# Scales and two weights made at the heads' end, the output stage's first tile split by group, and the first value matrix in quarters

## The chip, the cores and the metric

The kernel runs on one core of one Trainium2 chip. The metric is device time in microseconds of one execution; it is given as the median of the runs. Granted clock means the share of full speed that TensorE was given: 1.00 is 2.4 GHz and 0.50 is 1.2 GHz.

## What is computed

Two layers of a decoder are run for one prompt of 1040 tokens (16 learned ones in front) and for 8 short samples of 4 tokens. Layer 0 is stick-breaking attention beside a pooling mixer. Layer 1 is an mLSTM with 4 heads of width 512, in chunks of 128 tokens. The change touches the heads of layer 1 and the stage behind them:

```
v = einsum(xm, w_v)                         # value matrix of a head
num = w_inter * (q @ C) + s @ v             # numerator of a chunk
den = w_inter * (q @ n) + sum(s)
h = num / max(|den|, exp(-m))
C, n = decay * C + k'v, decay * n + sum k'  # state of a head, an output too
hn = (h - mean(h)) * rsqrt(var(h) + eps)    # over each head's 512 columns
out = (hn * g + skip * ca) * silu(z)
y = rmsnorm(h_res + out @ w_out)            # w_out is 2048 x 1024
```

## The kernel before

The program is a row of stages with a barrier of all engines between two of them. Each stage writes out what every engine does, in order, and hands work over by semaphores that count. An engine that waits holds up all that stands behind the wait in its own list. Matrix products are made in three parts, since each factor is kept as a rounded high half and the remainder as a low half: ScalarE rounds (a Copy into another tile), VectorE subtracts, TensorE multiplies high by high, high by low and low by high.

`heads` (from L1689) handles head after head, `e` from 0 to 3. For each it makes values for nine token tiles (`value_tile`, the 48 sample and learned tokens first, then eight tiles of 128), then keys and queries, and then eight chunks. In each chunk TensorE makes scores, turns keys, and updates the states; ScalarE rounds; VectorE weighs, adds into the states and takes the moments of the numerators (`moments`, L2346). GpSimd loads and stores the sample states `Cs`, 1 MB each, in two buffers. Before the first head, ScalarE rounds the whole value matrix and the whole key matrix (`high_wv(0)`, `high_wk(0)`, L2159), and VectorE makes their low halves (`low_w`, L2369), ahead of the first input pieces. For the next head these matrices are made within the chunk loop, behind chunks 4 and 6 (L2186, L2417).

SyncE's list ends with `load_ahead` (L1810), which loads the output stage's first inputs and the first 6 of the 16 weight blocks of `w_out` into room of its own, and `store_last` (L1821), which stores the last head's states, numerators and, behind them, the normaliser: four `out_n_p` stores of 128 single words each, `out_n_s`, and the samples' numerators.

`odd_output` (L2430) is the last stage. VectorE first makes the scales of all tiles from `den` and `mv` (`scales`, L2622; ScalarE takes the root between). For each of nine token tiles `i`, ScalarE normalises the numerator group by group (`normalise`, L2571: four groups of 512 columns, one for each head), TensorE transposes it (`turn`, L2522), VectorE multiplies and adds (`gate`, L2635), ScalarE rounds (`high_output`), VectorE subtracts (`low_output`), and TensorE multiplies by `w_out` in two halves of 512 columns (`project`). For tile 0 the 16 weight blocks are split into halves as well (`high_weights`, `low_weights`), and `project_first` goes block by block. The order around the change is written by hand: tile 0 is normalised, turned and gated in all four groups, then four weight blocks are split, then the low halves of all four groups are made, then the other weights. One signal covers the four groups of a `turn`. ScalarE and SyncE wait in `heads_stored` (L2464) for every store of the heads before `woh` or `wo_b` are written, as these lie over the heads' tiles. SyncE then loads blocks 6 to 15 in pairs, and behind them the numerator, `a` and `b` of tile 1.

Of the kernel before, what the change touches and what calls it, by code (L numbers as in the profile page):

```python
# [1688 lines left out]
def heads(nc, d, const, cols, metaw, decay8, gate_dram, x_dram, ca_dram, num_dram, a_dram, b_dram, mv, den, mid_at, xr, w, first, ahead, ahead_in, tail):  # L1689
# [5 lines left out]
    with ExitStack() as ctx:  # L1695
# [52 lines left out]
        vec = s.sem("vec")  # L1748
# [21 lines left out]
        def _(sp):  # L1770
# [39 lines left out]
            def load_ahead():  # L1810
                num, a, bv, wo = ahead
# [9 lines left out]
            def store_last():  # L1821
                e, cc = HC - 1, slice(DH * (HC - 1), DH * HC)
                new = d["out_C_s"].rearrange("l b h (k p) c -> (l b) h p k c", p=P)
                for b in range(LAST, B + 1):
# [7 lines left out]
                with nc.allow_non_contiguous_dma(reason="512 words"):  # L1832
                    for m in range(KH):
                        sp.dma_start(d["out_n_p"].rearrange("l b h (k p o) -> (l b h) p k o", p=P, o=1)[e, :, m],
                                     nall[:, m, NT - 1:NT]).then_inc(last_out, 16)
                sp.dma_start(d["out_n_s"].rearrange("l b h c -> (l b) (h c)")[:, cc], nrow[:, :]).then_inc(last_out, 16)
# [55 lines left out]
        def _(pe):  # L1892
# [5 lines left out]
            def value_tile(e, n):  # L1898
                i = order[n]
                rows, c = rows_at(i)  # L1900
                if n == 0:
                    pe.wait_ge(wlv, e + 1)
                    if e >= 1:
                        pe.wait_ge(parts_done, e)
                elif n == 1 and e >= 1:
                    pe.wait_ge(den_done, e)
# [3 lines left out]
                for k in range(KH):  # L1910
                    last = three(ps[0:rows, 7 - n % 2, :], xh[:, k, c], xl[:, k, c], wh[:, 0, k, :], wl[:, 0, k, :], k == 0, k == KH - 1)
# [154 lines left out]
        def _(act):  # L2066
# [21 lines left out]

            def high_wv(e):
                act.wait_ge(wv_in, 16 * (e + 1))  # L2090
                if e >= 1:
                    act.wait_ge(p_full, NJ * e)
# [66 lines left out]
            high_wv(0)  # L2159
            high_wk(0)  # L2160
            for e in range(HC):
                high_x(e, 0)
                high_x(e, 1)
                for n in range(NV):
# [14 lines left out]
                for c in range(1, NT):  # L2179
# [5 lines left out]
                    if e + 1 < HC:  # L2185
                        if c == 4:  # L2186
                            high_wk(e + 1)
                        elif c == 6:
                            high_wv(e + 1)
                act.wait_ge(parts_full, e + 1)  # L2190
                act.activation(t1[:, :], ps[:, 7, :], ACT.Copy).then_inc(parts_done, 1)

        @block.vector
        def _(dve):
# [171 lines left out]

            dve.memset(den[:, :, :], 1.0)
            dve.memset(mv[:, :, :, :], 0.0)
            low_w(0, whv, wlv, 0)  # L2369
# [60 lines left out]
def odd_output(nc, d, const, cols, mv, den, h_dram, num_dram, a_dram, b_dram, mid_at, ahead, ahead_in, tail):  # L2430

    with ExitStack() as ctx:
# [50 lines left out]
        def _(sp):  # L2483
            def load(i):
                j, (rows, c) = i % 2, rows_at(i)
                if i >= 2:
                    sp.wait_ge(t_full, i - 1)
# [309 lines left out]
```

## Time and profile before

| | |
|---|---|
| median of 3 runs | 2216.98 us (2215.8 to 2218.66) |
| the profiled execution's own time | 2218.28 us |
| its span, first to last instruction | 2216.6 us |
| mean granted clock | 0.952 |
| busy: TensorE, its weight loads, VectorE, ScalarE, GpSimd | 90%, 74%, 51%, 30%, 5% |
| moved by transfers | 282.67 MB, 128 GB/s on the mean |

In a timeline a row gives the start, the time taken, the engine, the line, the operation with its tiles, and the count of instructions merged into it. PE is TensorE's matmul, PEld its weight load, DVE is VectorE, ACT ScalarE, POOL GpSimd and SPq SyncE's queue of transfers. In brackets stands how long the engine had been idle, and what ended that. The profile page's shares are means over stages with different limits.

### The profile page before, as it was taken

How to read it: one execution, taken by the hardware profiler on the slowest of the kernel's cores; microseconds unless marked ns; L12 is line 12 of the kernel's file. 1: busy time of each engine (PE TensorE's matmuls, PEld its weight loads, DVE VectorE, ACT ScalarE, POOL GpSimd, SP SyncE). 2: the span in 40 equal slices, each digit the busy share in tenths (PEclk: the TensorE clock that was granted, in tenths of full speed). 3: DMA queues.
4: the chain of work that ended last, by engine and by line, in shares of the span. 5: the costliest groups of instructions: out<-in, count | busy, mean ns of one | idle time of the engine just before them, and what ended most of it. 6: DMA issues, size and time to landing. Idle time of an engine off the chain costs nothing. (4 is left out here: it accounts for less than half of the span.)

```text
span 2216.6 us, 28438 instructions
## 1 busy us (share of the span) xinstructions
PE 1998.7 (90%) x11425; PEld 1641.9 (74%) x11425; DVE 1121.5 (51%) x1816; ACT 674.0 (30%) x1184; POOL 118.7 (5%) x195
## 2 busy tenths in 40 slices
PE   5999998788767989999998899899999999968998
PEld 4999986555434869999998775595596577647885
DVE  5241114888333436444443458656855855774441
ACT  4211112777222223322222322321231232252221
POOL 0000000000220000000000001101200110100000
PEclk9999998999887999999999979999998999979999
DMA  4112113100774225756683325524533533665641
GB/s 154 39 42 60 48 40 114 42 1 1 241 256 161 79 47 118 125 129 162 124 206 124 119 76 209 175 87 179 203 128 123 209 129 133 251 232 170 192 139 34
DMA packets 174631, 282.67 MB, mean 128 GB/s; under 512 B 15667, under 2 KB 110711, under 8 KB 173386
## 3 DMA queue, kind: packets, MB, share of 16 engines
q1 hardware_dynamic: 146517, 179.54, 29.0%
q0 software_dynamic: 27840, 100.80, 12.5%
q8 instruction: 91, 1.49, 0.3%
q10 hardware_dynamic: 144, 0.52, 0.1%
q14 instruction: 39, 0.32, 0.1%
HBM read 185.70 MB, written 95.31 MB: 127 GB/s over the span
## 5 line engine op out<-in xcount | busy, mean ns | idle before, releaser
L1443 PE MATMUL pre_ps<-x_xh,pre_wh 128*128 128x358 f32 (+1 forms) x792 | 259.9, 328 | 6.7 <-DVE pre_wl L1565 6.7
L1444 PE MATMUL pre_ps<-norm_xl,pre_wh 128*128 128x358 f32 (+1 forms) x792 | 258.2, 326 | 0.0
L1445 PE MATMUL pre_ps<-x_xh,pre_wl 128*128 128x358 f32 (+1 forms) x792 | 257.6, 325 | 0.0
L426 PE MATMUL proj_ps<-x_xe,proj_wh 128*128 128x368 f32 x480 | 161.0, 335 | 4.8 <-DVE proj_wl L539 4.8
L428 PE MATMUL proj_ps<-x_xe,proj_wl 128*128 128x368 f32 x480 | 159.4, 332 | 0.0
L427 PE MATMUL proj_ps<-lo_xl,proj_wh 128*128 128x368 f32 x480 | 159.1, 331 | 0.0
L1443 PEld LDWEIGHTS pre_ps<-x_xh,pre_wh 128*128 128x128 f32 x792 | 149.3, 189 | 8.2 <-DVE pre_wl L1565 7.2
L1445 PEld LDWEIGHTS pre_ps<-x_xh,pre_wl 128*128 128x128 f32 x792 | 149.4, 189 | 0.0
L1444 PEld LDWEIGHTS pre_ps<-norm_xl,pre_wh 128*128 128x128 f32 x792 | 149.4, 189 | 0.0
L539 DVE TENSOR_TENSOR proj_wl<-all_w,proj_wh 128x1024 fp32r<-128x1024 f32 x24 | 29.2, 1225 | 193.0 <-ACT proj_wh L501 193.0
L1895 PE MATMUL head_ps<-head_cl,head_wh 128*128 128x358 f32 (+1 forms) x384 | 125.2, 326 | 0.0
L1894 PE MATMUL head_ps<-head_ch,head_wh 128*128 128x358 f32 (+1 forms) x384 | 125.0, 325 | 0.0
L1896 PE MATMUL head_ps<-head_ch,head_wl 128*128 128x358 f32 (+1 forms) x384 | 124.9, 325 | 0.0
L2034 PE MATMUL head_ps<-head_C,head_q 128*128 128x512 f32 x224 | 117.2, 605 | 0.0
L2318 DVE SCALAR_TENSOR_TENSOR head_Cs<-head_Cs,head_ub,head_ps 128x512 f32<-128x512 f32 x128 | 93.8, 747 | 41.9 <-PE head_ps L1988 41.9
L2542 PE MATMUL post_ps<-post_woh,post_oh 128*128 128x512 f32 (+1 forms) x256 | 102.2, 399 | 6.2 <-DVE post_ol L2654 6.2
L1988 PE MATMUL head_ps<-head_vs,head_kb 128*128 128x512 f32 x128 | 96.5, 761 | 6.2 <-DVE head_Cs L2318 6.2
L790 DVE TENSOR_TENSOR_SCAN attn_rest<-attn_neg 16x16 f32<-16x16 f32 (+8 forms) x72 | 89.9, 1248 | 22.6 <-ACT attn_neg L748 21.9
L2544 PE MATMUL post_ps<-post_woh,post_ol 128*128 128x512 f32 (+1 forms) x256 | 101.2, 395 | 0.0
L426 PEld LDWEIGHTS proj_ps<-x_xe,proj_wh 128*128 128x128 f32 x480 | 90.8, 189 | 5.2 <-DVE proj_wl L539 5.0
L427 PEld LDWEIGHTS proj_ps<-lo_xl,proj_wh 128*128 128x128 f32 x480 | 90.7, 189 | 0.0
L428 PEld LDWEIGHTS proj_ps<-x_xe,proj_wl 128*128 128x128 f32 x480 | 90.7, 189 | 0.0
(412 smaller groups left out, 4222.6 us busy)
## 6 DMA issues: line engine op xcount, KB each, us to landing
head_Cs<-in_state_C POOLq DMA_DIRECT2D x32, 1024.0 KB, 5.7
out_C_s<-head_Cs POOLq DMA_DIRECT2D x31, 1024.0 KB, 4.7
x_xnT<-in_cache_sb_k SPq DMA_DIRECT2D x64, 256.0 KB, 3.2
all_w<-in_w_in_c SPq DMA_DIRECT2D x32, 512.0 KB, 9.5
all_w<-in_w_in_a SPq DMA_DIRECT2D x24, 512.0 KB, 3.9
paged_vp<-in_cache_sb_v POOLq DMA_DIRECT2D x48, 256.0 KB, 3.9
x_dram<-low_low SPq DMA_DIRECT2D x16, 536.0 KB, 8.7
ca_dram<-low_low SPq DMA_DIRECT2D x16, 536.0 KB, 9.3
```

The costliest lines, as they stand in the source:

```text
L426: pe.matmul(out, wh[:, t % 2, k, :], xh[:, k, c0:c1], start=(k == 0), stop=False)
L427: pe.matmul(out, wh[:, t % 2, k, :], xl[:, k, c0:c1], start=False, stop=False)
L428: last = pe.matmul(out, wl[:, t % 2, k, :], xh[:, k, c0:c1], start=False, stop=(k == KD - 1))
L1443: pe.matmul(out, wh[:, t % 2, k, :], xh[:, k, c0:c1], start=(k == 0), stop=False)
L1444: pe.matmul(out, wh[:, t % 2, k, :], xl[:, k, c0:c1], start=False, stop=False)
L1445: last = pe.matmul(out, wl[:, t % 2, k, :], xh[:, k, c0:c1], start=False, stop=(k == KD - 1))
L1894: pe.matmul(out, ah, bh, start=start, stop=False)
L1895: pe.matmul(out, ah, bl, start=False, stop=False)
L1896: return pe.matmul(out, al, bh, start=False, stop=stop)
L2034: last = pe.matmul(ps[:, 4, :], q[:, k, seq(c)], C[:, k, :], start=(k == 0), stop=(k == KH - 1))
L2542: pe.matmul(out, high, woh[:, k, c], start=(k == 0), stop=False)
L2544: last = pe.matmul(out, low, woh[:, k, c], start=False, stop=(k == KI - 1))
```

## The change

In `heads`, the first head's value matrix is rounded and subtracted in four quarters behind the first input piece, and `value_tile` waits for each quarter; the key matrix follows behind the second input piece. `load_ahead` brings 4 weight blocks instead of 6, and blocks 0 and 1 are split in the last head behind chunk 4, their high halves into the room of the two that are no longer brought. The normaliser's stores go ahead of the last states' in `store_last`. `scales` and the root run at the end of `heads`, in place, in columns of `cols` that are no longer needed. In `odd_output`, a `turn` signals each group, gating and low halves go group by group, tile 0's groups and the weights are interleaved, block 0 and 1 need no wait, tile 1 is turned behind block 13 of `project_first`, and tile 1's outputs are made before tile 0's result is added. SyncE loads blocks 4 to 11, then numerator, `a` and `b` of tile 1, then blocks 12 to 15.

```diff
 def heads(...):   # SyncE
             def store_last():
                 new = d["out_C_s"].rearrange("l b h (k p) c -> (l b) h p k c", p=P)
+                sp.wait_ge(n_done, HC)
+                    for m in range(KH):
+                        sp.dma_start(d["out_n_p"]...[e, :, m], nall[:, m, NT - 1:NT]).then_inc(last_out, 16)
+                sp.wait_ge(small_done, HC)
+                sp.dma_start(d["out_n_s"]...[:, cc], nrow[:, :]).then_inc(last_out, 16)
                 for b in range(LAST, B + 1):
...
                 sp.dma_start(d["out_C_p"]...[e], C[:, :, :]).then_inc(last_out, 16)
-                    for m in range(KH):
-                        sp.dma_start(d["out_n_p"]...)
-                sp.dma_start(d["out_n_s"]...)
                 sp.wait_ge(fold_done, HC)
 # TensorE
             def value_tile(e, n):
-                if n == 0:
-                    pe.wait_ge(wlv, e + 1)
-                    if e >= 1:
-                        pe.wait_ge(parts_done, e)
+                if n == 0 and e >= 1:
+                    pe.wait_ge(wlv, e)
+                    pe.wait_ge(parts_done, e)
...
                 for k in range(KH):
+                    if n == 0 and e == 0:
+                        pe.wait_ge(wlv0, k + 1)
 # ScalarE
+            def high_first():
+                act.wait_ge(wv_in, 16)
+                for k in range(KH):
+                    act.activation(wh[:, 0, k, :], w[:, 0, k, :], ACT.Copy).then_inc(whv0, 1)
+            def high_outputs_ahead():
+                act.wait_ge(ahead_in[3], 16)
+                for k in range(HA_K):
+                    act.activation(ahead[5][:, k, :], ahead[3][:, k, :], ACT.Copy).then_inc(ahead_high, 1)
-            high_wv(0)
-            high_wk(0)
             for e in range(HC):
                 high_x(e, 0)
+                if e == 0:
+                    high_first()
                 high_x(e, 1)
+                if e == 0:
+                    high_wk(0)
...
+                    elif c == 4:
+                        high_outputs_ahead()
                 act.wait_ge(parts_full, e + 1)
                 act.activation(t1[:, :], ps[:, 7, :], ACT.Copy).then_inc(parts_done, 1)
+            act.wait_ge(var_done, 1)
+            act.activation(r2, r2, ACT.Sqrt).then_inc(root_done, 1)
 # VectorE
+            def low_outputs_ahead():
+                for k in range(HA_K):
+                    dve.wait_ge(ahead_high, k + 1)
+                    dve.tensor_tensor(ahead[4][:, k, :], ahead[3][:, k, :], ahead[5][:, k, :].bitcast(F32), ALU.subtract)
-            low_w(0, whv, wlv, 0)
-            low_w(1, whk, wlk, 0)
                 if e == 0:
                     low_x(e, 0)
+                    for k in range(KH):
+                        dve.wait_ge(whv0, k + 1)
+                        dve.tensor_tensor(wl[:, 0, k, :], w[:, 0, k, :], wh[:, 0, k, :].bitcast(F32), ALU.subtract).then_inc(wlv0, 1)
                     low_x(e, 1)
+                    low_w(1, whk, wlk, 0)
...
+                    elif c == 4:
+                        low_outputs_ahead()
                 denominators(e)
             folded(HC - 1)
-WA_K = 6
+            scales()       # the same nine steps, moved here
+WA_K = 4
+HA_K = 2

 def odd_output(...):   # SyncE
-            load(0)
+            load_rows(0)
             heads_stored(sp)
             for j in range((KI - WA_K) // 2):
                 sp.dma_start(wo_b[:, 2 * j:2 * j + 2, :], src_w[:, k, :]).then_inc(wo_in[j], 16)
-            load(1)
+                if j == 3:
+                    load(1)      # numerator, a and b of tile 1
+            load_rows(1)         # residual rows
 # TensorE
             def turn(i):
-                last.then_inc(t_full, 1)
+                    last.then_inc(t_full, 1)      # each group
             def project_first():
                 for k in range(KI):
-                    pe.wait_ge(wol_done, k + 1)
+                    if k >= HA_K:
+                        pe.wait_ge(wol_done, k - HA_K + 1)
                     pe.wait_ge(ol_done, k // KH + 1)
...
+                    if k == KI - 3:
+                        turn(1)
             project_first()
-            turn(1)
 # ScalarE
-            act.wait_ge(var_done, 1)
-            act.activation(r2[:, :, :], r2[:, :, :], ACT.Sqrt).then_inc(root_done, 1)
-            act.wait_ge(scale_done, 1)
             normalise(0)
-            heads_stored(act)
-            for k in range(KI):
-                high_weights(k)
-                if k == 3:
-                    high_output(0)
+            high_output(0, 0)
+            high_weights(2)      # heads_stored(act) ahead of it
+            high_weights(3)
+            high_output(0, 1)
+            high_weights(4)
+            high_output(0, 2)
+            high_weights(5)
+            high_output(0, 3)
+            for k in range(6, KI):
+                high_weights(k)
 # VectorE
+            def outputs(i):
+                gate(i, 0)
+                for e in range(1, HC):
+                    gate(i, e)
+                    low_output(i, e - 1)
+                low_output(i, HC - 1)
-            scales()
-            gate(0)
-            for k in range(KI):
-                low_weights(k)
-                if k == 3:
-                    low_output(0)
+            gate(0, 0)
+            gate(0, 1)
+            low_output(0, 0)
+            low_weights(2)
+            low_weights(3)
+            gate(0, 2)
+            low_output(0, 1)
+            low_weights(4)
+            gate(0, 3)
+            low_output(0, 2)
+            low_weights(5)
+            low_output(0, 3)
+            for k in range(6, KI):
+                low_weights(k)
+            outputs(1)
             for i in range(NT + 1):
                 add(i, 0)
-                if i < NT:
-                    gate(i + 1)
-                    low_output(i + 1)
+                if 1 <= i < NT:
+                    outputs(i + 1)
```

## Rows read from the trace of the kernel before

**Rows 1.** Timeline of all engines where the heads begin, 1218 to 1227 us.
```profile
1218.32 1.91 ACT L2093 ACTIVATE head_wh<-all_hw 128x2048 fp32r<-128x2048 f32 x1 [8.10 <-PEq L131]
...
1220.26 4.49 DVE L2214 TENSOR_TENSOR head_wl<-all_hw,head_wh 128x2048 fp32r<-128x2048 f32 x2 [1.71 <-ACT head_wh L2093]
1221.94 1.39 ACT L2074 ACTIVATE head_xh<-all_xr 128x192 fp32r<-128x192 f32 x3
...
1225.17 0.63 PE L1894 MATMUL head_ps<-head_wh,head_xh 128*48 128x512 f32 x1 [16.00 <-DVE head_xl L2200]
```

**Rows 2.** Timeline of all engines from the heads' end, 1962 to 1985 us.
```profile
1963.07 0.69 DVE L2364 BATCH_NORM_AGGREGATE all_mv<-head_bn 128x2 f32<-128x6 f32 x9
...
1966.19 1.28 ACT L2603 ACT_TABLE_LOAD   x1 [9.66 <-PEq L131]
...
1967.78 0.23 ACT L2603 ACTIVATE post_r<-post_r 128x36 f32<-128x36 f32 x1 [0.31 <-DVE post_r L2629]
...
1968.92 2.93 ACT L2576 ACTIVATE all_num<-all_num,post_r 128x512 f32<-128x512 f32 x4 [0.90 <-DVE post_r L2633]
...
1969.78 3.68 PE L2529 MATMUL post_ps<-all_const,all_num 128*128 128x128 f32 x16 [9.15 <-ACT all_num L2576]
...
1974.87 3.90 ACT L2590 ACTIVATE post_woh<-all_wo_a 128x1024 fp32r<-128x1024 f32 x4 [3.03 <-DMA num_dram<-head_s_num]
...
1978.89 4.62 DVE L2658 TENSOR_TENSOR post_wol_a<-all_wo_a,post_woh 128x1024 fp32r<-128x1024 f32 x4
...
1984.26 0.77 PE L2554 MATMUL post_ps<-post_woh,post_oh 128*128 128x512 f32 x1 [10.80 <-DVE post_ol L2654]
```

**Rows 3.** Timeline of TensorE between the first two output projections, 2008 to 2018 us.
```profile
2008.79 1.91 PE L2529 MATMUL post_ps<-all_const,post_num 128*128 128x128 f32 x16
...
2016.86 0.79 PE L2542 MATMUL post_ps<-post_woh,post_oh 128*128 128x512 f32 x1 [6.16 <-DVE post_ol L2654]
```

**Rows 4.** Timeline of VectorE in head 0: the moments of chunks 3 to 5.
```profile
1365.75 0.69 DVE L2348 BATCH_NORM_STATS2 head_bn<-head_num 128x6 f32<-128x512 f32 x1
...
1376.73 0.69 DVE L2348 BATCH_NORM_STATS2 head_bn<-head_num 128x6 f32<-128x512 f32 x1
...
1388.62 0.68 DVE L2348 BATCH_NORM_STATS2 head_bn<-head_num 128x6 f32<-128x512 f32 x1
```

**Rows 5.** Timeline of SyncE's queue, 1955 to 1980 us: issues of transfers.
```profile
1960.90 3.36 SPq L1834 DMA_DIRECT2D out_n_p<-head_nall  x4
...
1964.68 0.33 SPq L1838 DMA_DIRECT2D num_dram<-head_s_num  x1
...
1974.78 2.71 SPq L2504 DMA_DIRECT2D post_wo_b<-in_w_out_c  x5
...
1978.55 14.15 SPq L2494 DMA_DIRECT2D post_b<-b_dram  x1
```

**Rows 6.** Tile `head_nall`: landing of its 16 stores, `out_n_p`, behind their issue.
```profile
DMA to landing us min/median/max: 10.9/12.8/15.0
```

**Rows 7.** Windows: length, PE, PEld, DVE, ACT, POOL busy, PEclk, DMA share, GB/s.
```profile
1971.00:1972.00 1.00, 1.00 (x7) 1.00 (x6) 0.00 (x0) 0.84 (x2) 0.00 (x0) 0.50 0.32 29
1979.00:1980.00 1.00, 0.00 (x0) 0.00 (x0) 1.00 (x1) 1.00 (x3) 0.00 (x0) 0.50 1.04 410
1985.00:1989.00 4.00, 4.00 (x11) 3.12 (x10) 4.00 (x5) 4.00 (x5) 0.00 (x0) 0.50 1.03 417
1990.00:2008.00 18.00, 18.00 (x79) 14.62 (x79) 9.54 (x9) 5.20 (x7) 0.00 (x0) 1.00 0.85 274
2013.00:2013.50 0.50, 0.00 (x0) 0.00 (x0) 0.50 (x2) 0.00 (x0) 0.00 (x0) 0.51 1.16 295
```

**Rows 8.** Timeline of TensorE in the last head: the sample states of chunk 3.
```profile
1906.01 1.07 PE L1977 MATMUL head_ps<-head_Cs,head_qm 128*32 128x512 f32 x8 [0.41 <-DMA head_Cs<-in_state_C]
```

**Rows 9.** Transfers issued 1977 to 1980 us: size, median us from issue to landing.
```profile
post_num<-num_dram SPq DMA_DIRECT2D x1, 1024.0 KB, 15.2
...
post_b<-b_dram SPq DMA_DIRECT2D x1, 1024.0 KB, 21.7
```

More of the change, by code:

```diff
@@ L1686, in square, with heads @@
     return d[name].rearrange("l h (k p) c -> (l h) p k c", p=P)[e]
-def heads(nc, d, const, cols, metaw, decay8, gate_dram, x_dram, ca_dram, num_dram, a_dram, b_dram, mv, den, mid_at, xr, w, first, ahead, ahead_in, tail):
+def heads(nc, d, const, cols, metaw, decay8, gate_dram, x_dram, ca_dram, num_dram, a_dram, b_dram, mv, den, mid_at, xr, w, first, ahead, ahead_in, ahead_high, tail):
     QM = KH * XT
@@ L2474, in rows_at, with woh_at @@
             return (P, seq(i)) if i < NT else (NS, slice(0, NS))
+        def woh_at(k):
+            return woh_a[:, k, :] if k < HA_K else woh_b[:, k - HA_K, :]
         def wo_at(k):
-            return ahead[3][:, k, :] if k < WA_K else wo_b[:, k - WA_K, :]
+            return wo_a[:, k, :] if k < WA_K else wo_b[:, k - WA_K, :]
         def wol_at(k):
@@ L2508, in _ @@
                 load(i)
+                load_rows(i)
         @block.gpsimd
@@ L2541, in project @@
                     high, low = oh[i % 2][:, k, 0:rows], ol[i % 2][:, k, 0:rows]
-                    pe.matmul(out, high, woh[:, k, c], start=(k == 0), stop=False)
+                    pe.matmul(out, high, woh_at(k)[:, c], start=(k == 0), stop=False)
                     pe.matmul(out, high, wol_at(k)[:, c], start=False, stop=False)
-                    last = pe.matmul(out, low, woh[:, k, c], start=False, stop=(k == KI - 1))
+                    last = pe.matmul(out, low, woh_at(k)[:, c], start=False, stop=(k == KI - 1))
                 last.then_inc(y_full, 1)
@@ L2553, in project_first @@
                         c = slice(BANK * half, BANK * (half + 1))
-                        pe.matmul(ps[:, 4 + half, :], high, woh[:, k, c], start=(k == 0), stop=False)
+                        pe.matmul(ps[:, 4 + half, :], high, woh_at(k)[:, c], start=(k == 0), stop=False)
                         pe.matmul(ps[:, 4 + half, :], high, wol_at(k)[:, c], start=False, stop=False)
-                        last = pe.matmul(ps[:, 4 + half, :], low, woh[:, k, c], start=False, stop=(k == KI - 1))
+                        last = pe.matmul(ps[:, 4 + half, :], low, woh_at(k)[:, c], start=False, stop=(k == KI - 1))
                         if k == KI - 1:
                             last.then_inc(y_full, 1)
+                    if k == KI - 3:
+                        turn(1)
             turn(0)
             project_first()
-            turn(1)
             for i in range(1, NT + 1):
@@ L2613, in _ @@
                     normalise(i + 1)
-                    high_output(i + 1)
+                    for e in range(HC):
+                        high_output(i + 1, e)
                 squares(i)
@@ L2774, in program @@
                           w, w_in, xr, hw, first)
[L2775 to L2776 removed]
+        heads(nc, d, const, cols, metaw, decay8, gate_dram, x_dram, ca_dram, num_dram, a_dram, b_dram, mv, den, mid_at, xr, hw, first, ahead, ahead_in, ahead_high, tail)
+        odd_output(nc, d, const, cols, h_dram, num_dram, a_dram, b_dram, mid_at, ahead, ahead_in, tail)
 def kernel(**inputs):
```

120 lines of the change are left out of this document (60 added, 60 removed).

## Prediction

> **What bounds the kernel now.** I read the timelines at the three places that the diff touches, engine by engine, then the transfers' landing times, then the granted clock. One core runs the stages in turn, with a barrier between them, so what counts is how long TensorE stands still at each seam. At the start of the heads stage it stands still for 16.00 us, and the last thing it waits for is the low half of the first input, which VectorE makes only behind two whole weight matrices [rows 1]. Between the last head and the output stage it waits 9.15 us for the first normalised group, then 10.80 us for the first low half of the outputs [rows 2]; after the first projection it stands another 6.16 us, until tile 1 has been gated on VectorE [rows 3]. From there to the end TensorE runs without a gap, so time saved ahead of 2016.86 us is saved at the end.
>
> **The head start.** Before, ScalarE begins at 1218.32, rounds the value matrix (1.91 us), the key matrix, and the input (1.39 us for three pieces); VectorE subtracts both matrices in 4.49 us, then the first input piece, and the first matmul runs at 1225.17 [rows 1]. After, ScalarE rounds the 48-token input first, about 0.4 us (1.39 less two 128x512 pieces at about a quarter of 1.91 each), then the first quarter, about 0.5, to 1219.2. VectorE's quarter is a quarter of half of 4.49, 0.56, with overhead 0.68, to 1219.95; a hop of 0.15 gives a first matmul at 1220.1. That is 5.1 us earlier. Each further quarter costs VectorE 0.61, while TensorE takes 1.28 us for the three matmuls of one quarter at the low clock, so it is not starved. The key matrix now sits ahead of the low half of value tile 0 on VectorE: it ends near 1225.4, that low half near 1226.7, and TensorE wants it for tile 2 at 1226.9. Cover of 0.2 us is thin; if it is gone, some 0.3 us come back. I take -5.0 (bounds -5.1 and -4.5).
>
> **Two output weights in the last head.** Added there are two roundings on ScalarE (3.90/4, about 1 us each) and two subtractions on VectorE (4.62/4, about 1.16 each, 2.3 together) [rows 2], behind the moments of chunk 4. Before shows the same thing in heads 0 to 2: the subtraction of a whole matrix at that place, half of 4.49 us [rows 1], makes the step from moments to moments 11.89 us where the chunk before took 10.98 [rows 4]. So of 2.3 us VectorE's waits in the chunk swallow all but 0.9; I take +1.0 (bounds 0.9 and 2.4, the whole of it). ScalarE's part is in the same row's price. The two weights leave the output stage.
>
> **The stores of the normaliser.** SyncE now issues four out_n_p stores and out_n_s before the last state stores instead of behind out_C_p. At the end of the queue this shortens SyncE by 3.36 us and a little more [rows 5]. But the four go out just behind the load of the first numerator, in chunk 2 of the last head, among the state loads. What such a store does is seen at the end: each takes 10.9 to 15.0 us to land [rows 6]; behind them the next load crawls at 29 GB/s where 410 is usual [rows 7], and the last small store, issued at 1964.68, still holds the weights' issue at 1974.78 [rows 5]. Nothing behind them on SyncE is urgent before the last chunk, but on the shared engines the state loads are: the load for chunk 3 already comes 0.41 us late [rows 8]. Below, the cost is nothing, if that load is through and the next has slack; above, about 8 us, the length of the crawl. No row shows both together. I take +2.5, nearer to nothing, as only one load is in the air with no slack.
>
> **Scales ahead of the barrier.** Before, the stage's end is set by SyncE: its last issue ends at 1965.01 and the output stage begins at 1966.19, so 1.18 us go to the barrier. VectorE was done with the moments near 1963.8 and then computed the scales from 1966.2 to 1968.9 [rows 2, 5]. After, SyncE ends near 1962.8 (the last store can go when the fold is added, before 1962.4, as a statistics pass of 0.69 us stands between that and 1963.07), VectorE goes on from 1963.85 with the same 2.7 us to 1966.5, and the barrier makes it 1967.7; ScalarE normalises then instead of at 1968.92. That is -1.2 (bounds -0.7 and -1.5). The square root's table load, 1.28 us, ran ahead of ScalarE's wait before, and the root started 0.31 us after the load's end, for VectorE's chain [rows 2]; in the heads it falls in ScalarE's idle time, which begins 9.66 us before 1966.19, so I give it nothing, and 1.28 if it is exposed.
>
> The Trainium skill ("ScalarE: Activation LUTs", What ACT_TABLE_LOAD costs) puts a switch at 1283 ns and a drain of 1380 ns. The trace agrees on the load, 1.28 us, but the root starts 0.31 us after the load's end, so no such drain is seen. By that figure an exposed switch would make this part a loss of an estimated 1.5 us instead of a gain of 1.2.
>
> **The output stage to the start of tile 1's projection.** Times from here count from T0, the first normalising instruction (1968.92 before, 1967.7 after). Before, all 16 transposes ran in 3.68 us, then eight gating steps until 1978.89, four weight subtractions in 4.62, and the first matmul at T0+15.34 [rows 2]. After, the first transposed group is there at T0+1.8 (0.86 to the first transpose, 4 at 0.23), gating two groups takes until 4.6, the low half of group 0 ends at 5.25, weights 0 and 1 are ready, and the first matmul runs at T0+5.4. The heads' stores must have landed for weight 2: without the four slow stores ahead of it the last small store, issued near 1962.5, should land before T0.
>
> From T0+5.4 weights set the pace. VectorE makes its list (two gates, weight low halves, low outputs in between) at 1.16 us a weight and reaches weight 11 before TensorE wants it; TensorE needs six matmuls at 0.23 us (79 in 18 us at the full clock [rows 7], the outer ones cut), 1.38 us, for each weight, and with 1.4 us lost to the low clock would want weight 12 at T0+23.9. Here the order of the queue counts: four pairs of weights, then numerator, a and b of tile 1, and only then weights 12 to 15. Before, from the first weight issue at 1974.78 to the landing of b (1978.55 plus 21.7, 2000.25), eight transfers of 1 MB took 25.5 us [rows 5, 9]; the numerator, sixth of the eight, landed 15.2 us after its issue [rows 9]. The first pair now goes at about T0+0.7, and the pair with weight 12 is eighth: it lands at T0+26.2, and the last pair 2.6 us later (1.05 MB at 410 GB/s [rows 7]), 28.8. Rounding (1.04), subtracting (1.22) and hops put weight 12 at T0+28.5, 4.6 us late. Weight 13 follows to 31.3. ScalarE can normalise tile 1 only behind weight 15 (30.8), so the transposes of tile 1, which now stand behind weight 13, go at its pace and end at 34.2; weights 14 and 15 take 2.8. Tile 1's gating on VectorE runs beside this from 32.4; its first low half is ready at 36, so the 6.16 us gap goes. Projection 1 begins at T0+37.0.
>
> Before it began at T0+47.94 and its first seven matmuls ran at the low clock, 0.2 us longer each (11 in 4 us there [rows 7]), so 49.3 to compare [rows 3]. The gain is 12.3. The late weight can cost more: TensorE stops at T0+23.9, and in the gap before, it stopped at 2010.70 and the granted clock was at half from 2013.0 [rows 3, 7]. But what the clock takes from weights 12 and 13 is largely hidden behind ScalarE's 34.2; bounds for this are 0 and 1.5.
>
> **The sum.** -5.0 + 1.0 + 2.5 - 1.2 - 12.3 = -15.0 us. The profiled execution took 2218.28 us (span 2216.6, 1.7 around it), which gives 2203.3; it lies 1.30 above the median of the runs, 2216.98, so the forecast for the median is 2202.0.
>
> **Rivals.**
> (a) Weights 12 to 15 come in time, because the later transfers overlap more than the row shows. Then TensorE ends the first projection and the transposes at 5.4 + 22.1 + 1.4 + 0.4 + 1.9 = T0+31.2, 5.8 us better: 2196. For it: 410 GB/s in the weights' stretch [rows 7]. Against: eight transfers took 25.5 us with nothing else to serve.
> (b) The four small stores hold the state loads for the whole crawl, 8 us instead of 2.5: 2207.5. For it: the load that is already late [rows 8]. Against: it is late by 0.41 us only, beside a numerator load of 1 MB.
> (c) The heads' stores land as late as before even without the four in front, 10.1 us after issue [rows 5]. Issued near 1962.4, that is T0+4.8; every weight comes 4.1 later: 2206.
> (d) The other side: the four small stores block one after another rather than together, 8 us each, in the last head's chunks 2 to 5. At 32 us instead of 2.5 the kernel takes 2231.5; above 17.5 it is no faster, above 22 slower by 0.2%. Against: at the heads' end everything had landed some 10 us behind the last of the four issues.
> The Trainium skill ("DMA: Bandwidth & Descriptors", Queues, rings and completion order) says that a transfer's semaphore increment lands only after every earlier write of that engine, across its queues. By that rule the state traffic's completions would stand behind the small stores' writes, which speaks against moving them; no run here yet shows it.
> (e) The change does nothing that can be measured, the seams closing elsewhere: 2217.
>
> **How the numbers follow.** Forecast 0.48 (own range 2199 to 2205), (a) 0.20, (b) 0.16, (c) 0.10, (d) 0.04, (e) 0.02. A range from 2194 to 2209 holds all of the first four cases but their outer ends. A difference of 0.2%, 4.4 us, is about what a measurement of this kernel can tell from no change. Faster by more than that 0.93, within it 0.03, slower 0.04.
>
> **What would show it.** In the profile after: first matmul of the heads 1.8 us behind the barrier; chunk 4 of the last head near 11.9 us; late state loads in chunks 3 and 4 of that head; first normalising about 1.2 us sooner after the heads' last fold; first output matmul 5.4 us behind it; one TensorE wait of 4 to 5 us at weight 12, released by the weights' transfer; no gap ahead of tile 1's projection. The prediction is wrong if that wait is missing, if the chunks slip by more than 5 us, or if weight 2 waits for the heads' stores.

## The result, and the profile after

The changed kernel takes 2213.83 us against 2218.28 us for the kernel before (medians of 20 runs each). The medians differ by 4.5 us. The measured ratio, which is not the quotient of these medians (0.998), is 0.9959, interval 0.9942 to 0.9975: about 9 us faster, with 5.5 to 13 inside the interval. The forecast was 15. In later rounds the same two kernels gave 0.9943 (0.9919 to 0.9967). The direction holds; the size is too large. The profiled execution after has a span of 2211.5 us, 5.1 less than before.

The timeline where the heads begin, after, answers to [rows 1].
```profile
1220.65 0.36 ACT L2079 ACTIVATE head_xh<-all_xr 128x192 fp32r<-128x192 f32 x1 [8.11 <-PEq L131]
...
1220.92 2.17 ACT L2097 ACTIVATE head_wh<-all_hw 128x512 fp32r<-128x512 f32 x4
...
1221.57 2.50 DVE L2411 TENSOR_TENSOR head_wl<-all_hw,head_wh 128x512 fp32r<-128x512 f32 x4 [0.16 <-ACT head_wh L2097]
...
1222.41 0.63 PE L1898 MATMUL head_ps<-head_wh,head_xh 128*48 128x512 f32 x1 [10.92 <-DVE head_wl L2411]
```
The first product starts 1.76 us behind ScalarE's first instruction, where it was 6.85: 5.1 us gained. The lead does not stay there. By TensorE's 13th product it is 4.3 us, and it is 4.3 until the first head's chunks begin. There the granted clock falls to half, for some 24 us in the kernel before and for some 10 in the changed one. Two windows while TensorE works on the weighted keys there, first before, then after (columns as in [rows 7]):
```profile
1308.00:1318.00 10.00, 10.00 (x22) 4.65 (x20) 2.07 (x3) 0.00 (x0) 0.00 (x0) 0.50 0.15 59
```
```profile
1304.00:1312.00 8.00, 8.00 (x35) 4.56 (x34) 2.80 (x5) 0.38 (x2) 0.00 (x0) 1.00 0.46 174
```
By the 485th product the lead is 10.5 us. All twelve profiled kernels that have the quarters show this lead, `b_quarters` below, which has nothing else of the change, among them; `b_moved`, without the quarters, keeps the kernel before's times to 0.1 us. So these 6.2 us come with the early start, by way of the clock. Why the clock is then at half for less time is not shown.

VectorE's moments in the last head, chunks 2 to 5, after (of [rows 4] the counterpart in head 3):
```profile
1900.60 0.69 DVE L2368 BATCH_NORM_STATS2 head_bn<-head_num 128x6 f32<-128x512 f32 x1
1920.97 0.69 DVE L2368 BATCH_NORM_STATS2 head_bn<-head_num 128x6 f32<-128x512 f32 x1
1931.95 0.69 DVE L2368 BATCH_NORM_STATS2 head_bn<-head_num 128x6 f32<-128x512 f32 x1
1943.91 0.69 DVE L2368 BATCH_NORM_STATS2 head_bn<-head_num 128x6 f32<-128x512 f32 x1
```
The kernel before has chunks 2 and 3 at these times:
```profile
1904.97 0.69 DVE L2348 BATCH_NORM_STATS2 head_bn<-head_num 128x6 f32<-128x512 f32 x1
1916.43 0.69 DVE L2348 BATCH_NORM_STATS2 head_bn<-head_num 128x6 f32<-128x512 f32 x1
```
The step from chunk 4 to 5 is 11.96 us: the two weights cost the 1.0 that was expected. The step from chunk 2 to 3 is 20.37 us, where it was 11.46. That is 8.9 us lost in one place. Three timelines of after show why: TensorE's state product, GpSimd's queue and SyncE's queue.
```profile
1908.30 1.94 PE L1982 MATMUL head_ps<-head_Cs,head_qm 128*32 128x512 f32 x8 [7.07 <-DMA head_Cs<-in_state_C]
```
```profile
1892.98 0.75 POOL L1865 DMA_DIRECT2D head_Cs<-in_state_C  x1 [6.05 <-DMA out_C_s<-head_Cs]
1896.88 0.75 POOL L1876 DMA_DIRECT2D out_C_s<-head_Cs  x1 [3.15 <-DVE head_Cs L2338]
...
1911.57 0.75 POOL L1865 DMA_DIRECT2D head_Cs<-in_state_C  x1 [13.39 <-DMA out_C_s<-head_Cs]
```
```profile
1893.34 0.33 SPq L1821 DMA_DIRECT2D all_num<-num_dram  x1
1893.71 1.98 SPq L1829 DMA_DIRECT2D out_n_p<-head_nall  x4
```
Read them together. The load of chunk 3's state is issued at 1892.98 and used at 1908.30, 15.3 us later; TensorE has stood for 7.07 us, where it stood for 0.41 before [rows 8]. The state store of 1896.88 has landed at 1911.57, 14.7 us later. What SyncE put in between is the numerator's load, the four small stores and `out_n_s`; the experiments separate them. From issue to landing the load of chunk 3's state takes 15.3 us, first row, where it took 8.6 before, second row:
```profile
head_Cs<-in_state_C POOLq DMA_DIRECT2D x1, 1024.0 KB, 15.3
```
```profile
head_Cs<-in_state_C POOLq DMA_DIRECT2D x1, 1024.0 KB, 8.6
```
Windows show what the transfers did in 1901 to 1906 us, first after, then before.
```profile
1901.00:1906.00 5.00, 0.23 (x3) 0.00 (x0) 1.79 (x5) 0.89 (x2) 0.00 (x0) 1.00 1.23 59
```
```profile
1901.00:1906.00 5.00, 4.44 (x24) 3.31 (x24) 4.33 (x7) 0.60 (x3) 1.30 (x2) 1.00 1.00 353
```
The engines of the transfers are busy in both, at 59 GB/s against 353. The single packets in the trace tell whose bytes these are. The 256 packets of the load had all started by 1901.32, 8.3 us behind its issue, and before the change this took 8.3 us too. Behind them follow 16 packets of 4 bytes, the load's reports to the semaphore that TensorE waits for. They start between 1901.01 and 1901.32, but arrive between 1904.89 and 1908.26; before the change the last arrives 0.4 us behind the last start. So TensorE waited for a late report. The slow bytes are the state store's: its packets take up to 4.0 us each, where 0.16 is usual.

The longer wait is 6.66 us of the 8.9. The other 2.26 are the granted clock, which was at half when TensorE went on: from the state product to the next scores it took 7.72 us, where it took 5.46. The windows behind the wait, first after, then before:
```profile
1908.00:1913.00 5.00, 4.70 (x12) 1.72 (x13) 0.29 (x1) 0.00 (x0) 0.75 (x1) 0.50 0.58 188
```
```profile
1906.00:1911.00 5.00, 4.99 (x20) 2.35 (x20) 3.22 (x6) 0.77 (x2) 0.75 (x1) 1.00 0.53 208
```

The output stage after answers to [rows 2, 3]; here are ScalarE and TensorE, in order of time.
```profile
1973.29 2.93 ACT L2631 ACTIVATE all_num<-all_num,all_cols 128x512 f32<-128x512 f32 x4 [2.19 <-PEq L131]
...
1978.81 0.50 PE L2608 MATMUL post_ps<-all_woh_a,post_oh 128*128 128x512 f32 x1 [0.98 <-DVE post_ol L2694]
...
1987.21 0.50 PE L2608 MATMUL post_ps<-post_woh_b,post_oh 128*128 128x512 f32 x1 [1.24 <-DVE post_wol_b L2705]
...
2000.43 2.00 ACT L2644 ACTIVATE post_woh_b<-post_wo_b 128x1024 fp32r<-128x1024 f32 x2 [8.66 <-DMA post_wo_b<-in_w_out_c]
...
2002.80 0.79 PE L2608 MATMUL post_ps<-post_woh_b,post_oh 128*128 128x512 f32 x1 [5.21 <-DVE post_wol_b L2705]
...
2004.90 2.92 ACT L2631 ACTIVATE post_num<-post_num,all_cols 128x512 f32<-128x512 f32 x4
...
2008.08 2.17 PE L2582 MATMUL post_ps<-all_const,post_num 128*128 128x128 f32 x16
...
2012.87 0.40 PE L2595 MATMUL post_ps<-all_woh_a,post_oh 128*128 128x512 f32 x1
```
With T0 = 1973.29, the first output matmul runs at T0+5.5, weight 5 behind a wait of 1.24 us for VectorE, weight 12 at T0+29.5 behind a wait of 5.21 us for its transfer, and tile 1's projection, without a gap, at T0+39.6. The granted clock while weights 12 and 13 are multiplied is half:
```profile
2003.00:2008.00 5.00, 5.00 (x12) 3.81 (x13) 3.24 (x3) 4.81 (x6) 0.00 (x0) 0.50 0.73 295
```

The table splits the execution of each profiled kernel at the same marks: the heads' first ScalarE instruction, moments of chunk 0 and chunk 7 of the last head, T0, and the first matmul of tile 1's projection. Times in us.

| kernel | heads' start to chunk 0 | chunk 0 to 7 | chunk 7 to T0 | T0 to tile 1 | T0 to end |
|---|---|---|---|---|---|
| before | 664.4 | 77.7 | 8.6 | 47.9 | 247.7 |
| changed | 657.7 | 87.5 | 7.4 | 39.6 | 238.2 |
| changed, again | 660.5 | 87.5 | 7.4 | 37.9 | 236.5 |
| small stores early | 667.0 | 79.0 | 7.4 | 38.8 | 237.3 |
| small stores back | 660.9 | 78.4 | 7.4 | 43.3 | 242.1 |
| weights first | 663.5 | 88.3 | 7.4 | 34.1 | 234.4 |
| both | 657.2 | 78.7 | 7.4 | 33.8 | 234.2 |

From before to changed the four stages (the fourth column is part of the fifth) give -6.67, +9.85, -1.14 and -9.47: 7.4 us less. The first column varies by 10 us between kernels that have the same code there (667.0 with the small stores early, 657.2 with both edits), so only the other columns are compared below.

### The profile page after: what moved, and what is told of

It is laid out like the page before. It is cut to its first block and busy times, and to the rows that moved or that the text cites. A ratio compares the mean times of both kernels' runs of the same rounds, so it can differ in the third digit from the quotient of the medians.

```text
span 2211.5 us, 28433 instructions
## 1 busy us (share of the span) xinstructions
PE 2000.5 (90%) x11425; PEld 1644.3 (74%) x11425; DVE 1121.9 (51%) x1819; ACT 674.7 (31%) x1187; POOL 118.7 (5%) x195
## 5 line engine op out<-in xcount | busy, mean ns | idle before, releaser
L2597 PE MATMUL post_ps<-post_woh_b,post_ol 128*128 128x512 f32 (+1 forms) x224 | 88.3, 394 | 0.0
L2595 PE MATMUL post_ps<-post_woh_b,post_oh 128*128 128x512 f32 (+1 forms) x224 | 88.2, 394 | 0.0
```

The source lines that it names most:

```text
L2595: pe.matmul(out, high, woh_at(k)[:, c], start=(k == 0), stop=False)
L2597: last = pe.matmul(out, low, woh_at(k)[:, c], start=False, stop=(k == KI - 1))
```

## The experiments

**The small stores early** (`np_early`). Four stores of 128 words go out before the output stage's inputs are loaded.
```diff
 def load_ahead():
     sp.wait_ge(v_full, NV * HC)
+    sp.wait_ge(n_done, HC)
+    for m in range(KH):
+        sp.dma_start(out_n_p[HC - 1, :, m], nall[:, m, NT - 1:NT]).then_inc(last_out, 16)
     sp.wait_ge(p_full, NJ * HC)
...
 def store_last():
-    sp.wait_ge(n_done, HC)
-    for m in range(KH): ...
```


> The changed kernel, with the four stores of the last head's out_n_p issued before the loads ahead of the output stage, some 50 us before chunk 2 of that head; out_n_s stays in chunk 2. Theory (the 512 small words put there hold up the 1 MB transfers of the memory states behind them, and the state for chunk 3 lands late): the step of the last head's moments from chunk 2 to chunk 3 falls from 20.4 us to some 11.5, the product of chunk 3's state no longer waits some 7 us for its load, and the kernel takes some 9 us less than the changed one (about 0.4 per cent), some 18 less than the kernel before. Rival (the numerator's load and the state transfers alone collide, whatever the small stores do): the step stays near 20 us and the time does not move. Rival (the small stores cost the same wherever they are put): the step falls and some other step before it grows by 9 us, and the time does not move.

VectorE's moments of chunks 2 and 3:
```profile
1909.95 0.69 DVE L2368 BATCH_NORM_STATS2 head_bn<-head_num 128x6 f32<-128x512 f32 x1
1920.92 0.69 DVE L2368 BATCH_NORM_STATS2 head_bn<-head_num 128x6 f32<-128x512 f32 x1
```
The issue of the four, and the window around it:
```profile
1849.88 1.76 SPq L1819 DMA_DIRECT2D out_n_p<-head_nall  x4
```
```profile
1850.00:1853.00 3.00, 3.00 (x21) 3.00 (x20) 2.93 (x3) 1.44 (x3) 0.00 (x0) 1.00 0.10 1
```
The step is 10.97 us, and chunks 0 to 7 take 8.6 us less than in the changed kernel. TensorE's product of chunk 3's state starts at 1910.50 without a wait. At 1850 us no other transfer is in the air, and TensorE is busy throughout. The words' packets have all started by 1852.32, but the last of their reports arrives at 1858.33, 8.4 us behind the first issue: the stores are slow here too, only nothing waits behind them. So the cost does not belong to the stores as such. The rival by which it moves to an earlier place has one sign for it, the first column, 9.3 us longer than in the changed kernel; but `both` has the same early stores and is 0.5 shorter there. Median 2206.21, ratio 0.9881 (0.9849 to 0.9912). The numerator's load and `out_n_s` stayed in chunk 2, so the rival that blames the load falls.

**The small stores back at the end** (`np_back`).
```diff
 def store_last():
-    (out_n_p and out_n_s ahead of the last states)
...
     sp.dma_start(out_C_p ...)
+    (out_n_p and out_n_s)
     sp.wait_ge(fold_done, HC)
```


> The changed kernel, with the small stores (out_n_p, out_n_s) of the last head put back behind its out_C_p, where the kernel before has them. Theory: the step of the moments from chunk 2 to chunk 3 falls from 20.4 us to some 11.5 (9 less), and in exchange SyncE's queue ends some 10 us later, so the first weights of the output stage come later; the first output matmul is not held (weights 0 and 1 are ready), but weight 2 is, and weights 12 on come late too. The gain is then 9 us less a loss of 4 to 10: 0 to 5 us less than the changed kernel. Rival (the small stores have nothing to do with the late state): the step stays near 20 us and the kernel takes 4 to 10 us longer than the changed one.

Two of TensorE's waits in the output stage, T0 = 1964.89:
```profile
1979.26 0.79 PE L2606 MATMUL post_ps<-post_woh_b,post_oh 128*128 128x512 f32 x1 [3.07 <-DVE post_wol_b L2703]
...
1999.28 0.79 PE L2606 MATMUL post_ps<-post_woh_b,post_oh 128*128 128x512 f32 x1 [6.57 <-DVE post_wol_b L2703]
```
Chunks 0 to 7 take 9.1 us less, T0 to the end 3.9 more: the weights stand behind the slow stores, and both waits of TensorE are longer than the 1.24 and 5.21 us of the changed kernel. Net 5.2 less by the stages; 2207.75, ratio 0.9902 (0.9878 to 0.9927). At the end of the queue the stores are cheaper than in chunk 2, but not free.

**The weights first** (`weights_first`).
```diff
     for j in range((KI - WA_K) // 2):
         sp.dma_start(wo_b[:, 2 * j:2 * j + 2, :], ...)
-        if j == 3:
-            load(1)
+    load(1)
     load_rows(1)
```


> The changed kernel, with all six loads of weights 4 to 15 issued ahead of the numerator, product and offset loads of tile 1. Theory (12 and 13 wait for a load that the 3 MB of tile 1 were put in front of): the wait of 5.2 us ahead of weight 12 goes, the stretch between the first normalising instruction and tile 1's projection falls from 39.6 us to some 33 to 35, unless tile 1's own loads, now last, become late: their products would be needed by then some 31 us after the first normalising instruction and land some 28 to 32 us after it. So 4 to 7 us less than the changed kernel. Rival (the loads as a whole set this stretch, in whatever order): the wait moves to tile 1's transposes or products, the stretch stays within 2 us of 39.6, and the time does not move.

ScalarE's normalising of tile 1, and the first matmul of its projection, T0 = 1974.19:
```profile
1997.26 2.93 ACT L2630 ACTIVATE post_num<-post_num,all_cols 128x512 f32<-128x512 f32 x4 [0.65 <-DMA post_num<-num_dram]
...
2008.29 0.50 PE L2594 MATMUL post_ps<-all_woh_a,post_oh 128*128 128x512 f32 x1 [2.49 <-DVE post_ol L2693]
```
The wait at weight 12 is gone. Tile 1's own inputs are late now, and TensorE waits 2.49 us for the first low half of its outputs. The stretch is 34.1 us, 5.5 less; to the end it is 3.8 less than in the changed kernel. 2204.73, ratio 0.9893 (0.9867 to 0.9919).

**Both** (`both`): the two edits together.

> The changed kernel with both edits: out_n_p early, and the weights ahead of tile 1's loads. Theory: the two are in different stretches, so their gains add: 9 and 4 to 7, together 13 to 16 us less than the changed kernel (0.6 to 0.7 per cent), near 2200 or just below, some 22 to 25 below the kernel before. Rival (the loads as a whole set the output stage): 9 less than the changed kernel and no more.

Chunks 0 to 7 take 8.8 us less, T0 to the end 4.0 less: 12.8 by the stages, close to the sum of the two, 8.6 and 3.8, and a little under the range. Median 2200.85, ratio 0.9891 (0.9862 to 0.992), span 2196.6. Beside it on the same chip, one edit alone gave 2206.21 and 2204.73; with six runs each, that order is no proof, the stages are. It is the fastest of the versions by median and by span; by the ratio `np_early` is level with it.

**The head start alone, in the kernel before** (`b_quarters`). The edit is the change's own quarters, and nothing else.

> The kernel before, with the first head's start alone changed: first value matrix in quarters behind the first input. Theory: the first product starts 1.8 us behind the barrier instead of 6.85, and the kernel takes 5.1 us less than the kernel before (0.23 per cent). Rival (the head start is caught up later by something that both must wait for): the first product starts as early, but the time falls by under 2 us.

TensorE's first product, 1.75 us behind ScalarE's first instruction at 1220.87:
```profile
1222.62 0.63 PE L1895 MATMUL head_ps<-head_wh,head_xh 128*48 128x512 f32 x1 [10.94 <-DVE head_wl L2382]
```
Ratio 0.996 (0.9935 to 0.9985), 9 us less with 3 to 14 inside: the rival's 2 does not fit. The expected 5.1 does, but so do the 10.5 us by which this trace, too, leads at the 485th product.

**The small stores alone, in the kernel before** (`b_moved`). The edit is the change's own move of `out_n_p` and `out_n_s`.

> The kernel before, with only the small stores of the last head (out_n_p, out_n_s) moved into chunk 2. Theory (these stores hold up the state transfers behind them): the step of the moments from chunk 2 to chunk 3 grows from 11.5 to some 20 us, SyncE's tail is 10 us shorter (of no use, or up to 4 us of use, in the output stage of before), and the kernel takes 5 to 9 us longer than the kernel before (0.2 to 0.4 per cent). Rival (the late state comes from something else in the change): the step stays near 11.5 and the time falls or does not move.

Moments of chunks 2 and 3, and the state product of chunk 3:
```profile
1906.76 0.69 DVE L2350 BATCH_NORM_STATS2 head_bn<-head_num 128x6 f32<-128x512 f32 x1
1927.80 0.69 DVE L2350 BATCH_NORM_STATS2 head_bn<-head_num 128x6 f32<-128x512 f32 x1
```
```profile
1915.30 1.94 PE L1979 MATMUL head_ps<-head_Cs,head_qm 128*32 128x512 f32 x8 [7.92 <-DMA head_Cs<-in_state_C]
```
A step of 21.04 us, and the kernel is slower: 1.0042 (1.0022 to 1.0061), some 9 us. The one edit does the whole damage.

**How many words** (`np_quarter`, `np_words16`, `np_spread`). The stores are split between the early place and chunk 2; each line of the diff is one of the three kernels' part in chunk 2.
```diff
-    for m in range(KH): out_n_p[e, :, m]      # 4 stores of 128 words
+    for m in range(1):  out_n_p[e, :, m]      # np_quarter: one of 128
+    out_n_p[e, 0:16, 0]                       # np_words16: one of 16
+    for m in range(KH): out_n_p[e, 0:32, m]   # np_spread: 4 of 32
```


> The changed kernel, with three of the four stores of the last head's out_n_p issued early, and one left in chunk 2: 128 words there instead of 512. If the cost goes with the number of words, the step of the moments from chunk 2 to chunk 3 is some 11.5 plus 9 / 4, near 13.7 us, and the kernel takes some 7 us less than the changed one. If it is a cost that is paid once for any small store in front of the state transfers, the step stays near 20 us.

> The changed kernel, with 16 words of the last head's out_n_p left in chunk 2 (one store of 16 partitions) and the other 496 stored some 45 us earlier. If the 9 us are paid once for any small store among the state transfers, as 512 words (20.4 us) and 128 words (20.8) suggest, the step of the moments from chunk 2 to chunk 3 is again some 20 us. If they go with the words that fall on one block of the result or on one DMA engine (128 words are one block, and more blocks go side by side), 16 words cost an eighth: the step is some 11.0 to 12.6 us.

> The changed kernel, with 128 words of the last head's out_n_p left in chunk 2, but 32 from each of its four blocks (four stores of 32 partitions) instead of 128 of one block, and the other 384 stored early. If the time goes with the words that fall on one block of 512 adjacent bytes, with blocks side by side (16 words of a block: the step from chunk 2 to chunk 3 is 12.0 us; 128 words of one block 20.8; 128 words in each of four 20.4), 32 words cost a quarter of 9 us: the step is 12 to 14 us. If it goes with all words up to some number that 128 reach, or is paid in full from some tens of words on, it is 19 to 21 us.

Moments of chunks 2 and 3 in the three, in this order:
```profile
1906.31 0.69 DVE L2373 BATCH_NORM_STATS2 head_bn<-head_num 128x6 f32<-128x512 f32 x1
1927.11 0.69 DVE L2373 BATCH_NORM_STATS2 head_bn<-head_num 128x6 f32<-128x512 f32 x1
```
```profile
1903.13 0.69 DVE L2373 BATCH_NORM_STATS2 head_bn<-head_num 128x6 f32<-128x512 f32 x1
1915.17 0.69 DVE L2373 BATCH_NORM_STATS2 head_bn<-head_num 128x6 f32<-128x512 f32 x1
```
```profile
1904.92 0.69 DVE L2373 BATCH_NORM_STATS2 head_bn<-head_num 128x6 f32<-128x512 f32 x1
1922.03 0.69 DVE L2373 BATCH_NORM_STATS2 head_bn<-head_num 128x6 f32<-128x512 f32 x1
```
Steps of 20.80, 12.04 and 17.11 us. A single store of 128 words costs as much as four, and 128 words as 4 times 32 cost 5.7. The 0.6 of 16 words is no more than kernels without words in chunk 2 differ by (10.97 in `np_early`, 11.76 in `b_quarters`). The load's reports say it without the clock's part: the last arrives 0.4 us behind the last start with 16 words, 4.0 with 4 times 32, 7.6 with one store of 128 and 6.9 with four. So the price is neither one for each word nor one paid once for any store, and for the 4 times 32 both expectations missed (12 to 14 and 19 to 21). What rule it follows stays open. `np_quarter` took 2210.44, ratio 0.9953 (0.9933 to 0.9973), like the changed kernel. `np_words16` and `np_spread` were run once each (2206.56 and 2214.65 us), as were the two kernels that follow (2219.53 and 2219.08), so only their stages are read.

**Without the numerator's load in front** (`np_chunk4`) **and from GpSimd's queue** (`np_pool`).
```diff
 def store_last():                              # np_chunk4: behind out_n_s
-    sp.wait_ge(n_done, HC)
+    sp.wait_ge(num_done, NT * e + 4)
...
 @block.gpsimd                                  # np_pool
             load(b + 2)
+            if e == HC - 1 and b == 1:
+                for m in range(KH): pool.dma_start(out_n_p[e, :, m], ...).then_inc(n_out, 16)
```


> The changed kernel, with the four stores of the last head's out_n_p issued when chunk 3's moments can start, some 27 us after the numerator's load, instead of right behind it. Theory (small stores beside state transfers cost 9 us, with or without the numerator's load): the step from chunk 2 to chunk 3 falls to 11 to 11.5 us, and one or two of the steps after it, from 3 to 6, take some 9 us more together. Rival (only together with the 1 MB load in front of them on SyncE's queue): the early step falls and no later step grows by more than 1 us, and the kernel is some 9 us faster than the changed one.

> The changed kernel, with the four stores of the last head's out_n_p issued by GpSimd, behind its load of the state for chunk 3, instead of by SyncE. Theory (it is the writing of single words beside the state transfers that costs, whichever queue): the step from chunk 2 to chunk 3, or the one behind it, still takes some 20 us. Rival (SyncE's queue, on which the words stand behind the 1 MB load and beside GpSimd's, makes the cost): no step takes over 13 us.

Moments of chunks 2 to 4 with the stores in a later chunk, then of chunks 2 and 3 with GpSimd's:
```profile
1905.46 0.69 DVE L2368 BATCH_NORM_STATS2 head_bn<-head_num 128x6 f32<-128x512 f32 x1
1916.43 0.69 DVE L2368 BATCH_NORM_STATS2 head_bn<-head_num 128x6 f32<-128x512 f32 x1
1938.23 0.69 DVE L2368 BATCH_NORM_STATS2 head_bn<-head_num 128x6 f32<-128x512 f32 x1
```
```profile
1908.66 0.69 DVE L2368 BATCH_NORM_STATS2 head_bn<-head_num 128x6 f32<-128x512 f32 x1
1927.45 0.69 DVE L2368 BATCH_NORM_STATS2 head_bn<-head_num 128x6 f32<-128x512 f32 x1
```
The loss moves with the stores: one chunk on, the step from 3 to 4 is 21.80 us and that from 2 to 3 is 10.97. From GpSimd's queue it is 18.79. Neither the 1 MB load nor SyncE's queue is needed; the small stores beside the state transfers are. From GpSimd's queue the words are issued behind the load; 14 of its 16 reports arrive by 1909.89, and two at 1915.46 and 1915.57.

**The changed kernel again** (`changed_again`).

> The changed kernel once more, as the kernels with early small stores, with the weights first, and with both were timed against the kernel before in other rounds (0.9881, 0.9893, 0.9891) than the changed kernel was (0.9959). Stage by stage the traces give the changed kernel 7 us less than the kernel before, 0.33 per cent: a ratio of 0.9967, within 0.994 to 0.999, and the step of the moments from chunk 2 to chunk 3 again at 20 to 21 us. If those three ratios owe their size to their rounds rather than to their edits, the changed kernel too comes to some 0.990 here.

It came to 2211.61 us, ratio 0.9943 (0.9919 to 0.9967), with a step of 20.32 us. The stages' 0.9967 is at the interval's end, 0.990 outside it. So the ratios of the versions with the edits are not a matter of their rounds alone; how much each edit gives is read from the stages.

## Why the prediction was wrong, point by point

- **The head start** (-5.0): right at the first product, 5.1, but the term is not the whole effect. 4.3 of it are left by the 13th product, and 6.2 that were not forecast are added in head 0, where the granted clock is at half for a shorter time. Alone in the kernel before it gives a time that agrees with 5.1 and with 10.5.
- **Two output weights** (+1.0): right, 11.96 us for the step against 10.98.
- **The stores of the normaliser** (+2.5): this is the step that failed, the term was mis-sized. It measured 8.9 us, 6.7 of waiting and 2.3 at half the clock. The mechanism was the one named, a late state load in chunk 3, and the upper bound of about 8 us was nearly the value; "nearer to nothing" was the wrong choice, and the clock behind the wait was not in the term. It rested on one load being late. But the crawl at 29 GB/s [rows 7] was a row of these very stores beside other transfers, and the load for chunk 3 had no slack [rows 8]: both rows already spoke for rival (b). The sign that the prediction had named came: the chunks slipped by 9.9 us. The state store was held as well as the load, so the next load started late too. The landing times of [rows 6] were misread as those of the four stores at the heads' end: the twelve that have a landing are GpSimd's, of heads 0 to 2.
- **Scales ahead of the barrier** (-1.2): right, 1.1 between chunk 7 and T0. The square root's table load, at 1962.07, stayed hidden ahead of the root at 1970.87.
- **The output stage** (-12.3): the places were right, the size was not quite. The first output matmul (T0+5.5 for 5.4), the wait at weight 12 (5.2 us for 4.6) and the missing gap at tile 1 came as forecast. That TensorE reached weight 12 near the forecast, T0+24.3 for 23.9, is in part luck: the 1.4 us given to a low clock were not lost, at a granted clock of 1.00 from the first output matmul on, while the 1.24 us ahead of weight 5 were not forecast. The gain was 49.3 - 39.6 = 9.7 us, and 11.4 in the second profile. The prediction let tile 1's transposes run group by group at ScalarE's pace, to T0+34.2, with the low clock hidden behind ScalarE. But weight 12 came 1.0 later than worked out, and at half the clock weights 12 and 13 took 5.3 us, from 2002.80 to 2008.08. So TensorE was the later of the two: ScalarE was done with tile 1 at 2007.82, all 16 transposes ran only behind weight 13, and they ended at 2010.01, T0+36.7. The 2.5 us between 34.2 and 36.7 are nearly the whole miss of 2.6; the bound of 1.5 for the clock was too tight.
- **The sum.** With the measured terms, -5.1 + 1.0 + 8.9 - 1.1 - 9.7 = -6.0; the stages give -7.4, the medians -4.5, the ratios of the two sets of rounds some -9 and -13. The first error is 6.4 us, the second 2.6. That the sum comes so near to the stages is luck: of the lead of 10.5 us in head 0 the sum has 5.1, and the first column keeps 6.7, as later stretches of the same code took 3.9 back.
- **Rivals.** (b) is what happened, at 8.9 for 8, though with the change's other gains smaller than it assumed. (a) is false here, but `weights_first` shows that the late weights were a choice of order. (c) is false: weight 2 did not wait for the heads' stores; `np_back` shows that it does with the small stores in front. (d) is false: the four go side by side, and one costs as much as four. (e) is false, as 1 lies outside the interval.

The Trainium skill ("DMA: Bandwidth & Descriptors", Queues, rings and completion order) says that a transfer's semaphore increment lands only after the same engine's earlier writes, on any queue. The trace of the changed kernel agrees: the load's reports on GpSimd's queue arrived up to 6.9 us behind the last start, and 502 packets of 4 bytes had started on SyncE's queue, from 1898.3 on, by 1901.32. The prediction named this rule and gave it no price. Two things stay open: why packets of the state store themselves took up to 4.0 us, and why two of the load's reports were late in `np_pool`, where the words were issued behind the load.

## What to carry to other kernels

A store of single words is not cheap because it is small. Put it where no large transfer is in the air or needed next: here 50 us earlier, at no cost that its stages show, where 9 us were paid among 1 MB transfers and 4 at the end of a queue in front of weights. And when the only row of an unknown price shows the full price under like conditions, take that row, not the middle.

## What the runs showed of the hardware

Single words stored to memory beside 1 MB transfers hold these up by an amount that hardly grows beyond one store of 128 words. Over the 11.46 us of the step before, it is 0.6 us for 16 words, 5.7 for 4 times 32, 9.3 for 128, 8.9 for 4 times 128; of each but the first, 1.6 to 2.3 us are the half clock that follows the wait. What came late for TensorE was the load's report, not its packets. Alone the four stores' last report arrives 8.4 us behind the first issue, though they take but a tenth of the transfer engines for 3 us. The Trainium skill ("DMA: Bandwidth & Descriptors", Specifications) says that transfers below 512 bytes are done by reading, changing and writing back; no run here shows that, nor whether it makes the price.

The same code between the moments of head 1 and head 2 took 100.61 us in the changed kernel's profile and 107.63 in that of `np_early`, at granted clocks of 0.94 and 0.89; the windows, changed first:
```profile
1595.99:1696.60 100.61, 96.90 (x511) 80.98 (x510) 55.17 (x101) 28.41 (x49) 5.50 (x9) 0.94 0.34 121
```
```profile
1598.83:1706.46 107.63, 103.00 (x514) 84.07 (x513) 55.10 (x101) 28.32 (x49) 5.51 (x9) 0.89 0.32 113
```
Chunk steps within a head repeat to some tenths of a microsecond, while this stretch differs by 7 us between executions. An edit worth a few microseconds is read from its own stage.
